# Odd mixer of a two-layer decoder step: order of key loads, weight splits and query absorption

### What is the reference?

```python
def mla_project(c_q, c_kv, k_pe, pos, q_norm, w_uq, kv_norm, w_uk):
    q = (rms_norm(c_q, q_norm) @ w_uq).reshape(b, s, MLA_HEADS, NOPE_DIM + ROPE_DIM)
    q_nope = q[..., :NOPE_DIM]
    q_pe = rope(q[..., NOPE_DIM:], pos)
    k_pe = rope(k_pe[:, :, None, :], pos)[:, :, 0]
    ckv = rms_norm(c_kv, kv_norm)
    q_abs = jnp.einsum('bshn,chn->bshc', q_nope, w_uk)
    return q_abs, q_pe, ckv, k_pe
...
def mla_sample_attend(q_abs, q_pe, ckv, k_pe, pool_ckv, pool_kpe, page_table):
    past_ckv = pool_ckv[page_table].reshape(bd, past, c)
    past_kpe = pool_kpe[page_table].reshape(bd, past, ROPE_DIM)
    kc = jnp.concatenate([past_ckv, ckv], axis=1)
    kp = jnp.concatenate([past_kpe, k_pe], axis=1)
    sc = mla_scores(q_abs, q_pe, kc, kp)
    ...
    p = jax.nn.softmax(sc, axis=-1)
    return jnp.einsum('bhqj,bjc->bqhc', p.astype(kc.dtype), kc)
...
# in odd_mixer:
    o = jnp.einsum('bshc,chv->bshv', o_lat, w_uv).reshape(b, s, MLA_HEADS * V_DIM)
    return jnp.concatenate([c_out, o], axis=-1) @ w_out, conv_state, ckv, kpe
```

### What does the change do?

- SyncE issues the two first `odd_out` panels between key units 0, 1 and 2 instead of behind unit 2.
- For every key and value unit, the page numbers are read into registers before the waits for the home, not after them (for unit 0, after the wait for the page table).
- Home of unit 3 waits for `panel_done` of the last query panel in place of `q_done`; home of unit 4 waits for `absorbed` in place of `qa_done`.
- TensorE runs `absorb_turn` behind the third `nope_keys` instead of behind the first `mla_values_of`.
- For the last two heads VectorE does the rotated addition first and the split of the next panel after it.

```diff
--- before.py
+++ after.py
@@ -507,17 +507,19 @@
 
             if u == 0:
                 eng.wait_ge(table_landed, 16)
+            pages = page_numbers(eng, 4 * u)
+            if u == 0:
                 eng.wait_ge(ckv_done, KT)
             if u == 2:
                 eng.wait_ge(stored_conv, 32)
             if u == 3:
-                eng.wait_ge(q_done, HEADS)
+                eng.wait_ge(panel_done, ODD_OUT)
             if u == 4:
-                eng.wait_ge(qa_done, 1)
+                eng.wait_ge(absorbed, HEADS)
             if u >= K_SLOTS:
                 before = u - K_SLOTS
                 eng.wait_ge(scored[before % GB], scored_after(before // GB))
-            for i, page in enumerate(page_numbers(eng, 4 * u)):
+            for i, page in enumerate(pages):
                 eng.dma_start(keys[u % K_SLOTS][:, i], d["pool_kt"][bass.ds(page, 1)].rearrange("a p j c -> (a p) j c"))\
                    .then_inc(keys_landed[u % K_SLOTS], 16)
 
@@ -526,6 +528,8 @@
             home = VAL_HOME[u]
             if u == 0:
                 eng.wait_ge(table_landed, 16)
+            pages = page_numbers(eng, DB * PAGES + 4 * u)
+            if u == 0:
                 eng.wait_ge(panel_done, S_ODD)
             if uses_before(u) == 0 and home == 2:
                 eng.wait_ge(q_done, HEADS)
@@ -540,7 +544,7 @@
                 before = max(v for v in range(u) if VAL_HOME[v] == home)
                 for b in range(GB):
                     eng.wait_ge(valued[b], GROUPS + before + 1)
-            for b, page in enumerate(page_numbers(eng, DB * PAGES + 4 * u)):
+            for b, page in enumerate(pages):
                 eng.dma_start(vals[home][:, b], d["pool_v"][bass.ds(page, 1)].rearrange("a p c -> (a p) c"))\
                    .then_inc(vals_landed[home], 16)
 
@@ -600,9 +604,11 @@
             load_ffn(START["f2"], d["gu1"], d["down1"], 1)
             load_matrix(S_ODD, d["odd_in"])
             load_matrix(ODD_UQ, d["w_uq"])
-            for u in range(3):
-                load_keys(sp, u)
-            load_matrix(ODD_OUT, d["odd_out"], 0, 2)
+            load_keys(sp, 0)
+            load_matrix(ODD_OUT, d["odd_out"], 0, 1)
+            load_keys(sp, 1)
+            load_matrix(ODD_OUT, d["odd_out"], 1, 2)
+            load_keys(sp, 2)
 
             for u in range(3, GROUPS * ROWS * GB):
                 load_keys(sp, u)
@@ -1165,9 +1171,9 @@
                 nope_keys(1)
                 absorb()
                 nope_keys(2)
+                absorb_turn()
                 nope_keys(3)
                 mla_values_of(0)
-                absorb_turn()
                 mla_values_of(1)
                 mla_values_of(2)
                 turn_new()
@@ -1978,9 +1984,12 @@
                     dve.tensor_tensor(halves(qf[0:QK, h, :]), acc_of(n % 2, QK), halves(gate[0:QK, :]), ALU.mult)
                     dve.tensor_tensor(halves(silu[NOPE:QK, :]), ps[QK:P, 2 * (n % 2):2 * (n % 2) + 2, 0:TH], halves(sin[QK:P, :]), ALU.mult)\
                        .then_inc(acc_read, 1)
-                    split_next(n)
+                    if h < HEADS - 2:
+                        split_next(n)
                     dve.wait_ge(acc_read, n + 1)
                     dve.tensor_tensor(qf[NOPE:QK, h, :], qf[NOPE:QK, h, :], silu[NOPE:QK, :], ALU.add).then_inc(q_done, 1)
+                    if h >= HEADS - 2:
+                        split_next(n)
                     if h == 1:
                         invert(stat(4) + 2, up)
                     if h == 2:
```

### What does the profiler show before the change?

The page is one execution under the profiler, slowest core; times in us unless marked ns, Lnnn a source line. Parts: engine busy times, 40 slices in busy tenths (PEclk is TensorE's granted clock), DMA queues, the critical chain, the costliest instruction groups (busy, mean ns, idle before and its releaser), DMA issues.

```text
span 2175.9 us, 41419 instructions
## 1 busy us (share of the span) xinstructions
PE 2121.3 (97%) x16662; PEld 2038.6 (94%) x16662; DVE 1028.9 (47%) x1300; ACT 690.9 (32%) x908; POOL 274.1 (13%) x290
## 2 busy tenths in 40 slices
PE   9999999999999999999999999999888999999997
PEld 8999999997999999999999999999734799999997
DVE  6442444467644334455442444557635364423434
ACT  5221222237254222224531222222334245412221
POOL 0000112200400000031000001404135320000012
PEclk9999999999999999999999999999999999999999
DMA  4222432212232322222232223322479422222221
GB/s 142 87 96 79 131 107 93 91 69 72 69 109 87 103 71 87 94 90 78 87 105 69 87 87 103 111 88 83 131 216 272 139 88 87 102 76 84 87 99 67
DMA packets 68710, 218.65 MB, mean 100 GB/s; under 512 B 10186, under 2 KB 22645, under 8 KB 68544
## 3 DMA queue, kind: packets, MB, share of 16 engines
q1 hardware_dynamic: 58864, 191.00, 26.2%
q0 software_dynamic: 9184, 24.80, 4.0%
q10 hardware_dynamic: 576, 1.67, 0.2%
HBM read 212.67 MB, written 5.78 MB: 100 GB/s over the span
## 4 chain that ended last, share of the span: by engine, by line
PE 90%; DVE 4%; SPq 2%; ACT 1%; DMA 1%; issue 1%; DVEq 0%; ACTq 0%
PE ps L640 86%; SPq L521 1%; PE ps L1061 1%; DVE rinv L1537 1%; DMA keys<-pool_kt 1%; DVE w_lo L1527 1%; SPq L504 1%; PE ps L993 1%; PE ps L1088 0%; ACT prob L1305 0%; DMA x<-xT 0%; PE ps L659 0%; PE ps L943 0%; PE ps L980 0%; PE ps L968 0%
## 5 line engine op out<-in xcount | busy, mean ns | idle before, releaser
L1204 ACT ACTIVATE w_hi<-raw 128x1024 fp32r<-128x1024 f32 (+2 forms) x298 | 334.8, 1123 | 1183.2 <-PE ps L640 1172.5
L640 PE MATMUL ps<-hx_hi,w_hi 128*128 128x272 f32 x3376 | 702.2, 289 | 5.6 <-DVE w_lo L1527 3.0
L640 PE MATMUL ps<-hx_hi,w_lo 128*128 128x272 f32 x3376 | 699.2, 289 | 0.0
L640 PE MATMUL ps<-hx_lo,w_hi 128*128 128x272 f32 x3376 | 696.5, 288 | 0.0
L640 PEld LDWEIGHTS ps<-hx_hi,w_hi 128*128 128x128 f32 x3376 | 531.5, 188 | 10.4 <-issue 6.4
L640 PEld LDWEIGHTS ps<-hx_lo,w_hi 128*128 128x128 f32 x3376 | 531.0, 189 | 0.0
L640 PEld LDWEIGHTS ps<-hx_hi,w_lo 128*128 128x128 f32 x3376 | 527.5, 189 | 0.0
L1527 DVE TENSOR_TENSOR w_lo<-raw,w_hi 128x1024 fp32r<-128x1024 f32 (+2 forms) x298 | 421.2, 1413 | 102.9 <-ACT w_hi L1204 102.6
L640 PE MATMUL ps<-hid_hi,w_hi 128*128 128x272 f32 x1408 | 291.0, 288 | 0.0
L640 PE MATMUL ps<-hid_lo,w_hi 128*128 128x272 f32 x1408 | 290.7, 287 | 0.0
L640 PE MATMUL ps<-hid_hi,w_lo 128*128 128x272 f32 x1408 | 290.6, 287 | 0.0
(11 more groups left out here) (315 smaller groups left out, 1518.4 us busy)
## 6 DMA issues: line engine op xcount, KB each, us to landing
raw<-gu SPq DMA_DIRECT2D x175, 512.0 KB, 3.2
raw<-down SPq DMA_DIRECT2D x64, 704.0 KB, 4.0
keys<-pool_kt SPq DMA_DIRECT2D x128, 144.0 KB, 4.0
vals<-pool_v POOLq DMA_DIRECT2D x128, 128.0 KB, 4.2
raw<-odd_in SPq DMA_DIRECT2D x21, 512.0 KB, 3.2
raw<-even_in SPq DMA_DIRECT2D x14, 512.0 KB, 3.2
raw<-even_out SPq DMA_DIRECT2D x8, 512.0 KB, 3.2
raw<-odd_out SPq DMA_DIRECT2D x8, 512.0 KB, 4.6
```

What stands on the lines that cost most here:

```text
L640: last = pe.matmul(acc[slot][0:m, a, 0:TH], w, r[:, t, a * TH:(a + 1) * TH], start=(begin and t == tiles[0] and one == 0), stop=((end if s ...
L1204: act.activation(w_hi[slot][:, 0:cols], raw[slot][:, 0:cols], ACT.Copy).then_inc(w_hi_done, 1)
```

### How long did it take before?

| | |
|---|---|
| time, median of 3 | 2179.29 us (2178.36 to 2182.57) |
| profiled execution, its own time | 2177.57 us |
| its span | 2175.9 us |
| TensorE (PE) busy | 97% of the span |
| VectorE / ScalarE / GpSimd busy | 47% / 32% / 13% |
| chain that ended last, share of PE | 90% |
| DMA share over nine stretches of 10 us, 1610 to 1700 us | 0.87 to 1.07 (253 to 286 GB/s) |
| DMA share in the stretches 1570 to 1610 us | 0.66, 0.64, 0.50, 0.72 |
| SyncE waiting before register reads (L504) at 1545 to 1720 us | 14.0 us for scores, 10.1 us for `q_done`, 9.5 us for `qa_done` |

### Did it help?

About level: a run takes 0.45% less time than it did.

The changed kernel took 2170.04 us (median of 5 runs, 2164.28 to 2170.88); the kernel before, run beside it, 2182.45 us. The ratio is 0.9955, with a 95% interval of 0.9938 to 0.9971: 0.45% faster, 9.8 us of 2182.45 (6.3 to 13.5). The profiled execution took 2170.88 us.

The account below looks back on a forecast made before the run. TensorE was taken to set the pace, behind it the loads of the paged keys. Terms 5.1 + 2.5 + 1.4 + 1.0 = 10 us, less 0.5, gave 9.5 us: 2169.8 us, range 2164.5 to 2175.2.

Parts of the forecast that it names:

- The wait before absorption: Ahead of absorption on TensorE: last addition ends near 1562.3 us, before the first eight key products at 1563.5; whole 5.1 us goes.
- The clock that falls behind the wait: Eight key products after the wait took 6.14 us instead of 3.59; without it 2.4 GHz stays, 2.5 us more.
- Page numbers read ahead: Between a row's last score and the next unit's first load: reading took 1.5 us; read ahead, 1.4 us saved behind row 0.
- 1 us at the two later waits for keys: At the later 1.62 us wait and one like it, page numbers leave the chain; DMA engines busy, so 1 us in all.
- Earlier homes and the moved turn: Earlier third and fourth homes and the moved turn: claimed to only fill idle time, no gain counted.
- 0.5 us taken off for waits on other engines' copies: Taken off the 10 us sum for waits that other engines' copies may put in: 0.5 us.
- The other side: Earlier loads crowd DMA engines, 1610 to 1700 us; head start given back, clock falls: 2184 us; chances 0.10 same, 0.03 slower.

### Why was the prediction right, and where terms missed?

The main cause of the outcome, 9.8 us less (ratio 0.9955), is the place of the first odd_out panel in SyncE's order of loads. Before, it was issued behind three key units, took 4.39 us to land, and VectorE's queue, with its split at the head, stood still for 5.97 us; TensorE then idled 5.12 us ahead of absorption (the products that turn the sample queries into latent ones), and ran behind that at a lower clock. With nothing but the panels' loads put between the key units on the kernel before, the idle time fell to 0.20 us, row 0 of the eight rows of scores started 8.2 us earlier, counted from the first key product of the odd mixer, and the kernel took 7.2 us less (ratio 0.9967, 0.9952 to 0.9982). The whole change had a ratio of 0.9955 (0.9938 to 0.9971), 9.8 us. The other parts measured one by one, the additions alone on the kernel before, the page reads ahead taken out of the changed kernel, and the earlier homes with the moved turn taken out of it, each moved the ratio by 0.0009 or less, which is inside the intervals of about 0.0015 to either side.

- **The wait before absorption, 5.1 us forecast.** Absorption started 5.2 us earlier after the first key product (3.52 against 8.72). It was forecast that the last addition would end before the first eight key products do; it ended at 1563.4 us, they at 1564.5. (The forecast's own terms, 1559.9 us and three operations of 0.73, add up to 1562.1 and not 1562.3; either lies ahead of its 1563.5.) The two parts that the forecast took together are not equal: the additions ahead of the splits alone left 3.13 us of idle time, the loads alone 0.20.
- **The clock that falls behind the wait, 2.5 us forecast, 3.3 measured.** The term was too small since only the key products were counted. From absorption to row 0 the kernel before took 17.71 us and the one after 14.41. Of these 3.3 us the eight key products gave 2.4 (6.14 against 3.70 where they stand together at the upper level) and absorption itself 0.9 (1.93 against 1.07). The granted clock was 0.93 and 0.73 in the two stretches of 10 us from 1560 us, and 1.00 in both after. Where the idle time was only shortened, to 3.13 us, the products stayed slow (1.93 and 5.96 us). With most of the idle time of the kernel before filled by five matmuls whose result nobody reads, a ratio of 0.9981 (0.9966 to 0.9996) came though absorption started no earlier (1.0 us later in its trace): a part of the gain is clock and not wait. That run did not keep the clock all the way (0.83 from 1570 to 1580 us, behind 1.85 us that were still idle), so that the whole 3.3 us are not isolated by it; they rest on the durations, which go with the granted clock: in the kernel before it was 0.50 while absorption ran its 1.93 us. Nor is idle time the only thing that brings the clock down: with the panels' loads alone between the key units, it fell to 0.50 at 1579 us with TensorE busy throughout, and row 0 took 4.48 us, not 2.78. Why is open. The Trainium skill, page "TensorE: Matmul & The Clock Gate", section "What's actually happening", says that the array's clock has two levels, 1.2 and 2.4 GHz, that the lower is the default, and that activity releases it; the traces agree on the two levels, with 1.93 us for the sixteen records of absorption at the lower and 1.07 at the upper.
- **Page numbers read ahead, 1.4 us behind row 0.** A row of scores takes four units of keys (four loads each), and SyncE issues those for rows 1 and 2 one behind the other, from row 0's score on. From row 0 to the last units of row 2, five kernels that read the numbers behind the wait took 28.5 to 28.8 us, and the one whose idle time was filled 28.1; the changed kernel took 27.2, and 27.7 with the homes and the turn put back. With nothing but the reads put back into the changed kernel it was 1.4 us more (28.6 against 27.2), the size forecast; the other pairs give 0.5 to 1.6. It is the first reading and not all: with the reads put back, six readings stood between row 0's score and row 2's last load. In the changed kernel the chain goes over row 1's score instead, and two readings still stand behind that, since SyncE reads for the next unit only when the loads of the last are issued. In the whole time it can't be told: with the reads put back the ratio was 0.9960 (0.9945 to 0.9974).
- **1 us at the two later waits for keys: this term missed in the profiled execution.** At row 4 the wait fell from 1.62 to 0.25 us, 1.4 us: the last load went out 5.4 us after the score that frees its home, not 6.8, and took 5.1 us to land in both. At row 6 the wait grew from 1.10 to 1.91 us: the load went out 5.1 us after that score, not 7.3, but took 7.29 us to land, not 4.25, in a stretch with a DMA share of 1.07 (0.91 over the load of the kernel before). The clock was 0.83 from 1670 to 1680 us, and the products behind that wait took 3.40 us in place of 2.33. The forecast had set the two waits at 1 us in all for the busy DMA engines; here row 6 took back more than row 4 had gained (0.8 us of wait and 1.4 us of slower work up to row 7), and the head start fell from 11.4 us at row 4 to 9.3 at row 7. That the crowding is the cause is argued from the two shares and not shown, and it is one execution: with the homes and the turn put back and the numbers still read ahead, row 6 waited 1.21 us at a clock of 1.00. No gain is to be seen at row 6 in either. The Trainium skill, page "DMA: Bandwidth & Descriptors", section "Issuing engines are not separate DMA queues", states that loads from SyncE and from GpSimd end on the same 16 DMA engines and interleave; the trace agrees: from 1665 to 1675 us the packets of SyncE's queue took 64.0% of the 16 engines' time and those of GpSimd's 41.8%.
- **Earlier homes and the moved turn, nothing.** With both put back, row 0 started at 17.94 us (17.93) and the ratio was 0.9949 (0.9933 to 0.9965), no worse than the whole change.
- **0.5 us taken off for waits on other engines' copies.** None is to be seen up to row 0: from absorption to there it took 14.41 us in the changed kernel and in the four others without the long wait.

That the sum came out so close is partly luck, as misses were of opposite sign: 0.8 us too little for the clock, 0.5 us taken off for nothing, and too much at the later waits. The other side, that the whole head start is given back as longer waits, did not happen: the key loads are issued when a row has been scored, and so they move along with it. The traces have 7.7 us of gain from the first key product to the end, less than the 9.3 at the first output panel; what takes the difference is not known.

What stays open: how much of the 3.3 us between the gain of the loads with the additions (6.5 us) and that of the whole change (9.8 us) is real, since their intervals overlap.

### What carries over to other kernels?

Where one queue issues the loads of several consumers, look for the load that stands at the head of another in-order queue: the cost of its lateness is not the engine's that waits for it, but that of all the work behind it. Price an idle gap of TensorE as the gap and what the products behind it take more at the lower clock (here 5.1 us and 3.3), and expect no more than the cut itself from making such a gap shorter without closing it: here 2.0 us less idle time brought row 0 forward by 2.2 us, and none of the clock's 3.3 but 0.2. In a queue that works in order, preparing one transfer ahead of its wait shortens the way of that transfer only, and not of those behind it (here one reading of page numbers of six). A transfer's gain from an earlier issue has to be counted separately in a stretch where the DMA engines are full; there it may be taken back at the next wait.

### What did the runs show of the hardware?

- A wait of 3.13 us ahead of absorption cost as much in clock as one of 5.12: from absorption to row 0, 17.53 and 17.71 us, against 14.41 without.
- The length of a wait alone does not tell whether the clock falls behind it. It fell behind 1.85 us with five matmuls put into the idle time of the kernel before (0.83 over 10 us), behind 1.91 us at row 6 of the changed kernel (0.50 from 1676 to 1678 us), and behind 1.44 us at row 4 with the loads and the additions alone (0.50 from 1646 to 1648 us, 3.63 us for seventeen products in place of 2.33). It did not fall behind 1.62 us at row 4 of the kernel before (2.33 us).
- With the panels' loads alone moved, the clock was 0.50 from 1579 to 1581 us with TensorE busy for the whole of the 9 us before.
- SyncE takes 1.4 to 1.5 us to read four page numbers, and then about 1.9 us to issue the four loads of a unit: the readings of two units that follow one another start 3.4 us apart (1595.04 and 1598.42 us in the changed kernel).
- The same program differs from run to run by more than several of these terms: the kernel before took between 2173.05 and 2186.28 us in 23 runs.
